# Query rotation and swish of a retention head on GpSimd, key rotation at the head's start on VectorE

**Profiler page.** How to read it: one execution, slowest core, us unless ns; L and a number is a source line. 1 busy time by engine, 2 the same in 40 slices (tenths; PEclk the granted TensorE clock), 3 DMA queues, 4 the chain that set the end, 5 groups by cost and what they waited for, 6 DMA issues and landing times.

```text
span 901.8 us, 17007 instructions
## 1 busy us (share of the span) xinstructions
PE 875.2 (97%) x6908; PEld 856.7 (95%) x6908; DVE 473.2 (52%) x755; ACT 311.2 (35%) x454; POOL 64.4 (7%) x51
## 2 busy tenths in 40 slices
PE   6999999999999999999995999999999999999997
PEld 6999999999999999899995899999999999999995
DVE  6332666665787677766338544334433443334336
ACT  6211545544523222455324332123312331133322
POOL 1000000000000000200435200000000000000223
PEclk9999999999999999999997999999999999999997
DMA  9222212321312121122221122222222222222202
GB/s 296 94 94 93 85 54 77 104 71 58 120 50 97 52 99 47 53 95 93 94 93 47 48 77 71 86 94 94 94 93 93 88 69 76 94 94 93 94 2 99
DMA packets 78450, 77.18 MB, mean 86 GB/s; under 512 B 2944, under 2 KB 76304, under 8 KB 78416
## 3 DMA queue, kind: packets, MB, share of 16 engines
q1 hardware_dynamic: 69328, 70.53, 23.9%
q10 hardware_dynamic: 8448, 4.02, 1.6%
q0 software_dynamic: 640, 2.17, 0.7%
HBM read 71.70 MB, written 4.99 MB: 85 GB/s over the span
## 4 chain that ended last, share of the span: by engine, by line
PE 93%; DVE 4%; issue 1%; POOL 1%; ACT 1%; DMA 0%; ACTq 0%; DVEq 0%
PE acc L746 76%; PE wk L770 3%; PE wk L746 3%; PE wk L884 3%; DVE scaled L1394 1%; DVE act_lo L1414 1%; PE wk L846 1%; PE wk L845 1%; POOL act_lo L414 1%; PE wk L803 1%; PE wk L954 1%; PE acc L770 1%; PE wk L962 1%; PE wk L794 1%; PE wk L952 0%
## 5 line engine op out<-in xcount | busy, mean ns | idle before, releaser
L474 ACT ACTIVATE w_hi<-w_raw 128x1024 fp32r<-128x1024 f32 x123 | 130.4, 1060 | 454.0 <-PE acc L746 441.6
L746 PE MATMUL acc<-act_hi,w_hi 128*128 128x272 f32 x1264 | 267.3, 293 | 13.1 <-DVE act_lo L1414 9.9
L746 PE MATMUL acc<-act_hi,w_lo 128*128 128x272 f32 x1264 | 262.7, 289 | 0.0
L746 PE MATMUL acc<-act_lo,w_hi 128*128 128x272 f32 x1264 | 262.0, 289 | 0.0
L746 PEld LDWEIGHTS acc<-act_hi,w_hi 128*128 128x128 f32 x1264 | 199.3, 189 | 18.8 <-DVE act_lo L1414 11.3
L746 PEld LDWEIGHTS acc<-act_lo,w_hi 128*128 128x128 f32 x1264 | 199.7, 190 | 0.0
L746 PEld LDWEIGHTS acc<-act_hi,w_lo 128*128 128x128 f32 x1264 | 198.7, 190 | 0.0
L1097 DVE TENSOR_TENSOR w_lo<-w_raw,w_hi 128x1024 fp32r<-128x1024 f32 x123 | 150.4, 1223 | 36.4 <-ACT w_hi L474 36.2
L746 PE MATMUL acc<-mid_hi,w_hi 128*128 128x272 f32 x608 | 125.4, 287 | 0.0
L746 PE MATMUL acc<-mid_hi,w_lo 128*128 128x272 f32 x608 | 125.0, 288 | 0.0
L746 PE MATMUL acc<-mid_lo,w_hi 128*128 128x272 f32 x608 | 124.8, 287 | 0.0
(11 more groups left out here) (205 smaller groups left out, 803.4 us busy)
## 6 DMA issues: line engine op xcount, KB each, us to landing
w_raw<-in_w_in SPq DMA_DIRECT2D x44, 512.0 KB, 4.4
w_raw<-in_w_ff_up SPq DMA_DIRECT2D x32, 512.0 KB, 4.3
w_raw<-in_w_ff_down SPq DMA_DIRECT2D x32, 512.0 KB, 4.1
w_raw<-in_w_o SPq DMA_DIRECT2D x8, 512.0 KB, 3.9
x_nat<-in_x_prompt SPq DMA_DIRECT2D x4, 512.0 KB, 5.2
w_raw<-in_w_attn_out SPq DMA_DIRECT2D x4, 512.0 KB, 3.7
w_raw<-in_w_ret_out SPq DMA_DIRECT2D x4, 512.0 KB, 4.7
k_cache<-in_cache_attn_k SPq DMA_DIRECT2D x1, 1024.0 KB, 11.9
```

The costliest lines, as they stand in the source:

```text
L474: act.activation(w_hi[:, v % 2], w_raw[:, v // 2, :, P * (v % 2):P * (v % 2) + P], ACT.Copy).then_inc(hi_ready, 1)
L746: ins = pe.matmul(dst[:, n, 0:HALF], w[:, k, :], h[:, k, HALF * n:HALF * n + HALF], start=begin, stop=end)
```

**Old kernel.**

| what | value |
|---|---|
| time, median of 3 | 903.69 us (903.63 to 904.32) |
| profiled execution: its time, its span | 903.63 us, 901.8 us |
| TensorE busy, share of the span | 875.2 us, 97% |
| VectorE busy | 473.2 us, 52% |
| ScalarE busy | 311.2 us, 35% |
| GpSimd busy | 64.4 us, 7% |
| chain that ended last | PE 93%, DVE 4% |
| one head (285.9 to 316.0 us): PE, DVE busy | 30.10 us, 22.38 us of 30.10 |
| PE wait for rv before the transposes | 0.4 us, once |
| GpSimd tensor_tensor, 128x544, line 420 | 1719 ns, mean of 20 |

**Reference program.**

```python
qr = rotary(qr, pos)
kr = rotary(kr, pos) * (R_KEY_DIM ** -0.5)
# per head: s = (q k^T) * decay; o = s v + (q state) * decay_q; new_state = decay * state + k^T v
rn = head_group_norm(ret) * jax.nn.silu(gr)       # silu(g) = g * sigmoid(g)

def rotary(x, pos):                               # cos, sin of pos * inv
    x1, x2 = x[..., :half], x[..., half:]
    return concatenate([x1 * cos - x2 * sin, x1 * sin + x2 * cos])
```

**Modification.** In a head VectorE now copies the query to rq, rotates the key into rk, copies rv and only then signals `ret_ready`; the rotation of the next head's key a head earlier is gone. GpSimd gets a loop over the four heads: it rotates rq in place (two half products, a product, an add) once `q_copied` has come, and multiplies the gate row by its sigmoid once `gate_sig_ready` has come. VectorE waits for that product (`swish_ready`) at the head's end. ScalarE makes the high weights of the first tile before the sigmoid instead of after it.

```diff
+            pool.wait_ge(ret_const_in, 48)
+            pool.wait_ge(acc_free, 2 + 4 * G_GATE)
+            pool.wait_ge(attT_ready, PAIRS + 1)
...
+            with pool.Fori(0, RH) as i:
+                order.body(i, 3)
+
+                pool.wait_ge(q_copied, i + 1)
+                for to, frm in ((0, RD // 2), (RD // 2, 0)):
+                    order.after(pool.tensor_tensor(rope_q[to:to + RD // 2, :], rq[frm:frm + RD // 2, :], rope[frm:frm + RD // 2, 1, :], ALU.mult))
+                order.after(pool.tensor_tensor(rq[:], rq[:], rope[:, 0, :], ALU.mult))
+                pool.tensor_tensor(rq[:], rq[:], rope_q[:], ALU.add).then_inc(q_rotated, 1)
+                pool.wait_ge(gate_sig_ready, i + 1)
+                pool.tensor_tensor(gate_row[:], gate_row[:], gate_sig[:], ALU.mult).then_inc(swish_ready, 1)
...
             def retention(i, last=False):          # ScalarE
                 g = i + G_GATE
+                split_ahead(g, 0)
+
                 act.wait_ge(gate_copied, i + 1)
                 act.activation(gate_sig[:], gate_row[:], ACT.Sigmoid).then_inc(gate_sig_ready, 1)
-                split_ahead(g, 0)
...
-            def rotate_key(i):                     # VectorE
-
-                for to, frm in ((0, RD // 2), (RD // 2, 0)):
-                    ins = dve.tensor_tensor(rope_k[to:to + RD // 2, :], row(Z_RK + i, frm, frm + RD // 2), rope[frm:frm + RD // 2, 1, :], ALU.mult)
-                order.after(ins)
-                order.after(dve.tensor_tensor(row(Z_RK + i), row(Z_RK + i), rope[:, 0, :], ALU.mult))
-                order.after(dve.tensor_tensor(row(Z_RK + i), row(Z_RK + i), rope_k[:], ALU.add))
-
             def retention(i, last=False):
                 g = i + G_GATE
 
-                copy(rk[:], row(Z_RK + i))
-                copy(rv[:], row(Z_RV + i)).then_inc(ret_ready, 1)
+                copy(rq[:], row(Z_RQ + i)).then_inc(q_copied, 1)
                 copy(head_c[:], decay[:, bass.ds(i, 1), :].rearrange("p a c -> p (a c)"))
                 for to, frm in ((0, RD // 2), (RD // 2, 0)):
-                    dve.tensor_tensor(rope_q[to:to + RD // 2, :], row(Z_RQ + i, frm, frm + RD // 2), rope[frm:frm + RD // 2, 1, :], ALU.mult)
-                order.after(dve.tensor_tensor(rq[:], row(Z_RQ + i), rope[:, 0, :], ALU.mult))
+                    dve.tensor_tensor(rope_k[to:to + RD // 2, :], row(Z_RK + i, frm, frm + RD // 2), rope[frm:frm + RD // 2, 1, :], ALU.mult)
+                order.after(dve.tensor_tensor(rk[:], row(Z_RK + i), rope[:, 0, :], ALU.mult))
+                dve.tensor_tensor(rk[:], rk[:], rope_k[:], ALU.add)
+                copy(rv[:], row(Z_RV + i)).then_inc(ret_ready, 1)
                 copy(gate_row[:], row(Z_RG + i)).then_inc(gate_copied, 1)
-                dve.tensor_tensor(rq[:], rq[:], rope_q[:], ALU.add).then_inc(q_rotated, 1)
                 to_z(g, 0, Z_GATE + 4 * i)
                 split_ahead(g, 0)
...
-                if not last:
-                    rotate_key(i + 1)
...
-                dve.wait_ge(gate_sig_ready, i + 1)
-                dve.tensor_tensor(gate_row[:], gate_row[:], gate_sig[:], ALU.mult)
...
                 dve.wait_ge(ret_tr, i + 1)
+                dve.wait_ge(swish_ready, i + 1)
...
-            rotate_key(0)
```

More of the change, by code:

```diff
@@ L260, in build @@
         k_out, v_out, v_cache_in = sem("k_out"), sem("v_out"), sem("v_cache_in")
-        ret_const_in, gate_sig_ready, q_rotated = sem("ret_const_in"), sem("gate_sig_ready"), sem("q_rotated")
-        gate_copied = sem("gate_copied")
+        ret_const_in, gate_sig_ready, swish_ready, q_rotated = sem("ret_const_in"), sem("gate_sig_ready"), sem("swish_ready"), sem("q_rotated")
+        q_copied, gate_copied = sem("q_copied"), sem("gate_copied")
         ret_ready, rkv_tr, rk_nat_ready, rv_nat_ready = sem("ret_ready"), sem("rkv_tr"), sem("rk_nat_ready"), sem("rv_nat_ready")
@@ L410, in _ @@
             pool.dma_start(state_in[:], a["state_retention"].rearrange("h d e -> d h e")).then_inc(ret_const_in, 16)
+            pool.wait_ge(ret_const_in, 48)
+            pool.wait_ge(acc_free, 2 + 4 * G_GATE)
+            pool.wait_ge(attT_ready, PAIRS + 1)
+            pool.wait_ge(k_out, 32 * PAIRS + 32)
+            pool.wait_ge(v_out, 32 * PAIRS + 32)
+            with pool.Fori(0, RH) as i:
[7 more added lines that the diff above has]
+                pool.tensor_tensor(gate_row[:], gate_row[:], gate_sig[:], ALU.mult).then_inc(swish_ready, 1)
+            order.leave(RH)
             for k in (2, 3):
@@ L1262, in branch_low, with row @@
                     .then_inc(in_lo, 1)
-            def row(slot, frm=0, to=P):
-                return z[frm:to, bass.ds(slot, 1), :].rearrange("p a c -> p (a c)")
-            def rotate_key(i):
-                for to, frm in ((0, RD // 2), (RD // 2, 0)):
-                    ins = dve.tensor_tensor(rope_k[to:to + RD // 2, :], row(Z_RK + i, frm, frm + RD // 2), rope[frm:frm + RD // 2, 1, :], ALU.mult)
-                order.after(ins)
-                order.after(dve.tensor_tensor(row(Z_RK + i), row(Z_RK + i), rope[:, 0, :], ALU.mult))
-                order.after(dve.tensor_tensor(row(Z_RK + i), row(Z_RK + i), rope_k[:], ALU.add))
             def retention(i, last=False):
                 g = i + G_GATE
-                copy(rk[:], row(Z_RK + i))
-                copy(rv[:], row(Z_RV + i)).then_inc(ret_ready, 1)
+                def row(slot, frm=0, to=P):
+                    return z[frm:to, bass.ds(slot, 1), :].rearrange("p a c -> p (a c)")
+                copy(rq[:], row(Z_RQ + i)).then_inc(q_copied, 1)
                 copy(head_c[:], decay[:, bass.ds(i, 1), :].rearrange("p a c -> p (a c)"))
                 for to, frm in ((0, RD // 2), (RD // 2, 0)):
-                    dve.tensor_tensor(rope_q[to:to + RD // 2, :], row(Z_RQ + i, frm, frm + RD // 2), rope[frm:frm + RD // 2, 1, :], ALU.mult)
-                order.after(dve.tensor_tensor(rq[:], row(Z_RQ + i), rope[:, 0, :], ALU.mult))
+                    dve.tensor_tensor(rope_k[to:to + RD // 2, :], row(Z_RK + i, frm, frm + RD // 2), rope[frm:frm + RD // 2, 1, :], ALU.mult)
+                order.after(dve.tensor_tensor(rk[:], row(Z_RK + i), rope[:, 0, :], ALU.mult))
+                dve.tensor_tensor(rk[:], rk[:], rope_k[:], ALU.add)
+                copy(rv[:], row(Z_RV + i)).then_inc(ret_ready, 1)
                 copy(gate_row[:], row(Z_RG + i)).then_inc(gate_copied, 1)
-                dve.tensor_tensor(rq[:], rq[:], rope_q[:], ALU.add).then_inc(q_rotated, 1)
                 to_z(g, 0, Z_GATE + 4 * i)
@@ L1348, in retention @@
                     split_ahead(g, 3)
-            rotate_key(0)
-            order.flatten()
             with dve.Fori(0, RH - 1) as i:
-                order.body(i, 13)
+                order.body(i, 10)
                 retention(i)
```

**Estimate beforehand.** TensorE was taken to bound the retention heads. 0.3 + 1.8 = 2.1 us of TensorE idle in three heads and about 1.8 us more in the first make 8 us: 911 us predicted, range 905 to 920.

**Outcome.** Slower: a run takes 3.0% more time than it did.

The changed kernel takes 931.32 us (930.7 to 932.03) against 903.66 us, a ratio of 1.0305 with a 95% interval of 1.0291 to 1.0318: 27.7 us slower. The forecast was 911 us. The profiled execution has a span of 929.0 us against 901.8 us.

The account below looks back on a forecast made before the run.

Parts of the forecast that it names:

- bad case: Retention heads: full alternation of GpSimd and VectorE costs 4 to 5 us a head, giving 920 us.
- relief of VectorE buys nothing: Four retention heads: they run at TensorE's pace, with only 0.4 us of waits, so work taken off VectorE is off the path.
- the key's slack: Later heads: the key has 3.0 us of slack; rotated ahead of ret_ready, it comes 0.3 us late.
- how often GpSimd holds VectorE up: Key's rotation: GpSimd gets in at the wait between product and add, delaying the add by one operation, about 1.8 us.
- q is in time: Before the scores: GpSimd's four rotations, about 7 us, end near 297; TensorE wants q at 295.34 plus 2 us, adding little.

**Why the prediction was wrong.**

The direction was right, and so was the idea that GpSimd's reads of SBUF (the memory on the chip that both engines work in) hold VectorE up. How often they do so was wrong, and what the wait does to TensorE's clock was left out. The forecast was 911 us (905 to 920), the time is 931.32 us, and the measured loss of 27.7 us is nearly four times the 7.3 us forecast. (The forecast's own terms add up to 8.1 us, and its bad case of 4 to 5 us a head to 16 to 20 us, that is 920 to 924 us and not 920; neither slip matters beside the two steps below.)

**The main cause.** GpSimd rotates q at the very time at which VectorE rotates the key that TensorE waits for, and the two engines take turns, instruction by instruction. TensorE's waits grew by 16.9 us, and its clock fell to half behind them. With GpSimd's start moved behind the key's rotation, and nothing else changed, the kernel took 905.36 us. TensorE's wait for rv went from 17.3 us over four heads to 0.2 us. The operations and their engines were those of the changed kernel; only their timing was another. The gate's product on GpSimd and ScalarE's new order were still in it, so they are not the cause of more than the 1.9 us that were left.

**Right: relief of VectorE buys nothing.** TensorE sets the pace in the retention stage; in the kernel before it waited there 0.4 us for VectorE. Nothing was gained by taking instructions off VectorE.

**Right: the key's slack is used up, but harmlessly.** The forecast was that the rotated key comes 0.3 us late in each of three heads. With q's rotation back on VectorE and the key left at the head's start the kernel took 904.46 us (ratio 0.9993, 0.9975 to 1.0011), and TensorE waited for the key in no head. The move did take away a reserve of 3.0 us. With the key rotated a head earlier, as before the change, and q on GpSimd the kernel took 907.58 us: there only copies stood beside GpSimd's rotation, and their delay reached TensorE in the first head alone (a wait of 2.0 us).

**Wrong: how often GpSimd holds VectorE up.** The step said that VectorE runs on while its instructions are back to back, so that GpSimd gets in once, at the wait between product and add, and costs 1.8 us a head. It was read from one place in the kernel before, the end of the stage, where four subtractions of VectorE took 2.61 us while GpSimd's stood waiting. But the same place showed the other case as well: once GpSimd was in, VectorE's next two subtractions, also back to back, took 3.00 us (1.22 us at 378.08 and 1.86 us at 379.22, instead of 0.70 us each). The forecast also let GpSimd begin some 3 us behind the copy of q; it begins right behind it. In the retention head GpSimd starts first (291.35 us against 291.42) and from then on they alternate: each of VectorE's four instructions takes about 1.8 us instead of 0.72, and the four together 7.1 us instead of about 2.9. That is 4.2 us more a head. TensorE's waits for rv grew by 16.9 us (17.3 less the 0.4 of before). The forecast had named full alternation only as the bad case, at 920 us, the upper end of its range. With TensorE's clock kept up, the kernel took 922.68 us, near that case.

The Trainium skill states the mechanism on the page "SBUF — State Buffer", section "Who interferes with whom": a VectorE instruction with two inputs in SBUF contends with a GpSimd instruction that reads SBUF. The traces agree: the key's product, with both inputs in SBUF, was stretched to 1.76 us, while, with GpSimd's start moved, an evacuation of a column tile with one input from PSUM kept 0.72 us beside GpSimd's products.

**Left out: TensorE's clock.** The forecast's sum priced a wait by its own length. But TensorE's granted clock fell from 2.4 to 1.2 GHz about 2.3 us into the wait of 4.28 us in the second head, and stayed there for the first 4.9 us of work behind it. That work took 2.3 us longer than in the kernel before (9.4 against 7.1 us from the transposes to the scores), and 8.6 us longer over the four heads (2.5, 2.3, 2.2 and 1.6 us). With 30 matmuls that compute nothing filling most of each wait, the clock stayed at 2.4 GHz and the kernel took 922.68 us, 8.6 us less, though VectorE made the key no faster (3.66, 1.79 and 1.77 us). The page of the kernel before held the hint in another stage: in its slice 22 (473 to 496 us) the clock stands at 7 where TensorE's busy share is 5. The trace shows 1.2 GHz there from 478.3 to 488.5 us, with waits of 0.9 us ahead of it and one of 4.4 us in it, and once more from 502.2 to 505.6 us behind three waits of 1.8 to 1.9 us. The forecast did not price it.

The Trainium skill has this on the page "TensorE: Matmul & The Clock Gate", section "Part 1: The HAM clock gate (the "warmup" mystery)": "the default state is throttled, and activity releases the throttle". The filled waits agree with it: the granted clock stayed at 1.00 through all four heads.

**The sum as it should have been.** 16.9 us more waiting for rv and 8.6 us at the lower clock make 25.5 of the 27.2 us between the two spans. The rest lies behind the heads: from 406.3 to 409.7 us, behind the two waits of 1.3 and 0.8 us at the merge of the branches, the changed kernel runs at 1.2 GHz (0.55 from 406 to 409 us), where the kernel before stayed at 1.00 behind the same waits. 3.4 us at half speed cost 1.7 us. Why those waits brought the clock down in one and not in the other is open.

**Right: q is in time.** The forecast let GpSimd's rotation end just about when TensorE wants q. In every run it was ready before the scores.

**What to carry to other kernels.**

Before work is moved to GpSimd, look at what VectorE does in the same microseconds and whether TensorE waits for it: the price is not GpSimd's own time, but that each of VectorE's instructions with both inputs in SBUF, and some of its copies, can wait for one of GpSimd's. Put GpSimd's share beside work that has slack, as one moved wait did here (931.3 to 905.4 us), before giving up the offload. And where TensorE has never waited, price a new wait of some microseconds with the slower clock behind it: here half as much again (8.6 us on 16.9).

**What the runs showed of the hardware that was not expected.**

- How the two engines share differs with how they meet. Where VectorE was running back to back when GpSimd came, it finished a weight subtraction and did four subtractions in 2.61 us, each at its usual length, while GpSimd's first instruction stretched to 4.77 us (end of the stage, kernel before). That one ended at 378.7 us; with the 1.35 us that such an instruction takes undisturbed (an estimate), it began to run near 377.4 us, just as VectorE began an instruction with one input from PSUM (377.45 us). Where GpSimd had started 0.07 us earlier than VectorE's first product, they alternated one to one.
- Being in first is not all. With the key early and q on GpSimd, VectorE had just begun a copy when GpSimd came (287.67 against 287.70 us), and behind it stood still for 0.16 us for its own result. The two copies behind that gap were held up, although the second followed the first without a gap. So once GpSimd was in, VectorE's running back to back did not keep it out. No run varied this alone; the rule behind it is open.
- The turns overlap a little. Undisturbed, GpSimd's instruction of 128x544 takes 1.35 us (with its start moved) and VectorE's 0.72 us, together 2.07 us; a turn of both took about 1.76 us.
- A copy on VectorE with one SBUF input, normally 0.44 us, took 1.35 and 1.59 us beside GpSimd.
- In the kernel with the key early, TensorE's clock fell to half at the end of a wait of only 2.0 us (1.00 from 256 to 258 us, 0.51 from 258 to 260 us, with the work taken up at 258.15 us).
